# Modulation chunks moved from attention units to the output projection, with a later gate row

**Profile.** One profiled execution on the slowest core, in us unless ns is written; L12 is line 12 of the kernel. 1 busy time (PEld: TensorE's weight loads), 2 busy tenths in 40 slices (PEclk: granted clock), 3 DMA queues, 4 the chain that ended last, 5 costly groups with the idle time before them and its releaser, 6 DMA issues.

```text
span 1681.0 us, 22772 instructions
## 1 busy us (share of the span) xinstructions
PE 1556.0 (93%) x7868; PEld 795.2 (47%) x7868; DVE 866.8 (52%) x2815; ACT 346.2 (21%) x776; POOL 467.2 (28%) x437
## 2 busy tenths in 40 slices
PE   6999899899998999999979997988999999999996
PEld 2886345444344444444447853453444344444443
DVE  3789653544344444434266986455444444344432
ACT  2521433111111111111153224330111111111111
POOL 0340010233333233323114301104333333233320
PEclk9999999999999999999989998999999999999998
DMA  9422935799999999999732247239999999999993
GB/s 399 157 101 106 380 115 220 300 405 412 414 412 415 413 412 415 413 414 413 304 132 101 100 156 314 76 135 404 395 411 414 413 414 413 413 413 413 414 412 164
DMA packets 82516, 534.83 MB, mean 318 GB/s; under 512 B 15120, under 2 KB 18460, under 8 KB 26336
## 3 DMA queue, kind: packets, MB, share of 16 engines
q1 hardware_dynamic: 69344, 508.13, 74.6%
q0 software_dynamic: 13056, 25.22, 4.0%
HBM read 537.95 MB, written 5.80 MB: 323 GB/s over the span
## 4 chain that ended last, share of the span: by engine, by line
PE 67%; DMA 23%; DVE 5%; issue 2%; ACT 2%; SPq 1%; POOL 0%; DVEq 0%; ACTq 0%
PE PSB L986 24%; DMA RING<-in_exp_w_up 13%; PE PSB L999 9%; DMA WB<-in_exp_w_up 8%; PE PSB L893 5%; PE PSB L1033 3%; PE PSB L1034 3%; PE PSB L978 2%; PE PSB L720 2%; PE PSB L929 1%; PE PSB L956 1%; PE PSB L939 1%; PE PSB L930 1%; DMA RING<-in_wmod 1%; PE PSB L955 1%
## 5 line engine op out<-in xcount | busy, mean ns | idle before, releaser
L986 PE MATMUL PSB<-RING,EX 128*32 128x512 f32 (+2 forms) x1408 | 376.5, 607 | 28.7 <-DMA RING<-in_exp_w_up 15.7
L986 PE MATMUL PSB<-WB,EX 128*32 128x512 f32 (+2 forms) x1344 | 371.4, 597 | 18.5 <-DMA RING<-in_exp_w_up 10.5
L594 POOL DMA_INDIRECT XG<-h_rows,IDX x272 | 279.1, 1026 | 149.3 <-issue 72.8
L603 POOL TENSOR_SCALAR SCAT<-CST,LSTT 128x384 fp32r<-128x384 f32 x68 | 85.5, 1257 | 561.6 <-DVE IDX L1852 520.0
L999 PE MATMUL PSB<-RING,AT 128*32 128x512 f32 (+2 forms) x752 | 210.8, 597 | 0.0
L986 PEld LDWEIGHTS PSB<-RING,EX 128*32 128x32 f32 (+2 forms) x1408 | 116.7, 127 | 183.2 <-issue 183.2
L986 PEld LDWEIGHTS PSB<-WB,EX 128*32 128x32 f32 (+2 forms) x1344 | 114.6, 127 | 174.5 <-issue 174.5
L1928 DVE TENSOR_TENSOR YL<-PSB,YH 128x512 fp32r<-128x512 f32 x136 | 94.1, 692 | 189.0 <-ACT YH L1421 189.0
L999 PE MATMUL PSB<-WB,AT 128*32 128x512 f32 (+2 forms) x672 | 189.1, 597 | 0.0
L1844 DVE COPY LCOL<-PSB 128x6 f32<-128x6 f32 x68 | 11.2, 165 | 337.1 <-PE PSB L1017 288.4
L1033 PE MATMUL PSB<-YH,SCAT 128*128 128x512 f32 x408 | 171.7, 421 | 2.8 <-DVE YL L1928 2.8
(11 more groups left out here) (296 smaller groups left out, 1975.9 us busy)
## 6 DMA issues: line engine op xcount, KB each, us to landing
RING<-in_exp_w_gate SPq DMA_DIRECT2D x64, 1024.0 KB, 14.3
RING<-in_exp_w_up SPq DMA_DIRECT2D x64, 1024.0 KB, 17.8
WB<-in_exp_w_gate SPq DMA_DIRECT2D x64, 1024.0 KB, 14.6
WB<-in_exp_w_up SPq DMA_DIRECT2D x64, 1024.0 KB, 19.1
RING<-in_exp_w_down SPq DMA_DIRECT2D x64, 1024.0 KB, 18.4
WB<-in_exp_w_down SPq DMA_DIRECT2D x64, 1024.0 KB, 18.3
RING<-in_wmod SPq DMA_DIRECT2D x16, 2048.0 KB, 11.7
KSYS<-in_wmod SPq DMA_DIRECT2D x8, 2048.0 KB, 10.4
```

The source lines that it names most:

```text
L594: pool.indirect_dma_start(XG[:, s % 2, g * 256:(g + 1) * 256], None, h_quarters, bass.IndirectOffsetOnAxis(ap=IDX[:, s, g:g + 1], axis=0), ...
L603: nc.gpsimd.tensor_scalar(SCAT[:, s % 2, :], cst("iota"), LSTT[:, s:s + 1], None, ALU.is_equal).then_inc(p_scat, 1)
L986: mm = nc.tensor.matmul(PS[6][s0:s0 + w, :].rearrange("p (w f) -> p w f", w=2), e(k, s0, w), rawgu[n % NBUF][:, k], start=(k == 0), stop=( ...
```

**Timings so far.**

| | before |
|---|---|
| median of 3 executions | 1683.75 us (1681.57 to 1684.99) |
| span of the profiled execution | 1681.0 us |
| TensorE busy | 1556.0 us, 93% |
| VectorE busy | 866.8 us, 52% |
| ScalarE busy | 346.2 us, 21% |
| GpSimd busy | 467.2 us, 28% |
| moved by DMA | 534.83 MB, mean 318 GB/s |
| chain that ended last | TensorE 67%, DMA 23%, VectorE 5% |

**Task.**

```python
mod = cond @ p['w_mod'] + p['b_mod']              # (1024) @ (1024, 6144), two conditions
sh1, sc1, g1, sh2, sc2, g2 = jnp.split(mod[:, None, :], N_MOD, axis=-1)
h = rms_norm(x, p['g_pre_mix']) * (1.0 + sc1) + sh1
y, k, v = mixer(h, p, l, ctx_kv, ang)             # convolutions, attention, then @ w_out
x = x + g1 * rms_norm(y, p['g_post_mix'])
h = rms_norm(x, p['g_pre_ffn']) * (1.0 + sc2) + sh2
y = moe(h.reshape(B * L, D), p).reshape(B, L, D)  # 64 experts, 8 per token, and a shared one
x = x + g2 * rms_norm(y, p['g_post_ffn'])
```

**Patch.** Section 5 of each layer (its two last chunks, 10 and 11 or 22 and 23) is taken out of the attention units and multiplied behind the first and the second tile of the output projection. The other six chunks of the units stand in units 0, 1, 2, 4, 5 and 7. The sections form groups 0-1, 2-4, 5 with the next layer's 0-1, and, in layer 1, 2-4 and 5 alone. The gate row of the first residual is written and read in its old place; that of the second is computed after the first expert unit on VectorE, and written and read behind the weight loads of the third expert unit (s == 2) on the sync engine.

```diff
-        SECS = ((0, 2), (2, 6), (6, 8), (8, 12))
+        SECS = ((0, 2), (2, 5), (5, 8), (8, 11), (11, 12))
         def fill(l, i):
             first = 4 if l == 0 else 16
-            return first + i if i < 8 else None, 2 * l + 1 if i == 8 else None
+            j = (0, 1, 2, None, 3, 4, None, 5)[i] if i < 8 else None
+            return None if j is None else first + j, 2 * l + 1 if i == 8 else None
...
+            def gate_rows_out(l, r):
+
+                sp.wait_ge(d_mod, 9 * l + (5 if r == 0 else 9))
+                sp.dma_start(g_rows[l, r].rearrange("c (q k) -> q c k", k=KD), GC[:, r]).then_inc(g_out, 16)
+                sp.wait_ge(g_out, 16 * (2 * l + r + 1))
...
-                for i in range(3, NUN):
-                    if fill(l, i)[0] is not None:
-                        mod_in(fill(l, i)[0])
-                    if i == 7:
-                        sp.wait_ge(mod_used, 10 if l == 0 else 22)
-                        weight_in(l, "o1")
-                if l == 0:
-                    mod_in(12)
-                    mod_in(13)
-                sp.wait_ge(d_mod, 8 * (l + 1))
-                for r in range(2):
-                    sp.dma_start(g_rows[l, r].rearrange("c (q k) -> q c k", k=KD), GC[:, r]).then_inc(g_out, 16)
-                sp.wait_ge(g_out, 32 * (l + 1))
+                for j in range(first + 3, first + 8):
+                    mod_in(j)
+                sp.wait_ge(mod_used, first + 6)
+                weight_in(l, "o1")
+                gate_rows_out(l, 0)
                 gate_rows_in(l, 0)
                 if l == 0:
-                    mod_in(14)
-                    mod_in(15)
+                    for j in range(12, 16):
+                        mod_in(j)
...
                 for t in range(NT):
-                    if t == 2:
-                        sp.wait_ge(d_x, 6 * l + 3)
-                        gate_rows_in(l, 1)
                     sp.wait_ge(a_tk, 6 * l + 2 * t + 2)
...
+                    if s == 2:
+                        gate_rows_out(l, 1)
+                        sp.wait_ge(d_x, 6 * l + 3)
+                        gate_rows_in(l, 1)
                     if s == 2 and l + 1 < DEPTH:
...
                 w_out(l, 1, 0)
+                mod_chunk(10 if l == 0 else 22)
+                w_out(l, 1, 1)
+                mod_chunk(11 if l == 0 else 23)
+                to_features(l, 1, 0)
                 if l == 0:
                     mod_chunk(12)
-                w_out(l, 1, 1)
+                w_out(l, 2, 0)
                 if l == 0:
                     mod_chunk(13)
-                to_features(l, 1, 0)
-                w_out(l, 2, 0)
...
-                if l == 0:
-                    mod_columns(2)
+                mod_columns(2 * l + 2)
...
                     if s == 0:
                         excess(l)
+                        modulation(l, 5, 6, MODC)
+                        gates(1)
...
-                        modulation(l, 2, 6, MODC)
+                        modulation(l, 2, 5, MODC)
                         gates(0)
                         scale(1)
-                        gates(1)
```

More of the change, by code:

```diff
@@ L241, in build @@
         EX = HTF[:, 0:1536].rearrange("p (b c n) -> p b c n", b=2, c=2)
-        MROWS = (GROW[:, 0, :],) + (CO[:, :, :].rearrange("p a b -> p (a b)")[:, 0:DM],) * 3
+        MROWS = (GROW[:, 0, :],) + (CO[:, :, :].rearrange("p a b -> p (a b)")[:, 0:DM],) * 4
         SQ = QT[:, :, :].rearrange("p a b -> p (a b)")
@@ L263, in build @@
         SPECB = ((0, 2, 6), (1, 1, 1))
-        ROWB = (6, 6, 4, 6)
-        COLB = (6, 5, 4, 5)
+        ROWB = (6, 6, 4, 6, 4)
+        COLB = (6, 5, 4, 5, 4)
         YB = ((6, 0, 2), (0, 2, 4))
@@ L493, in _ @@
                 weight_in(l, "t2")
+                first = 4 if l == 0 else 16
                 tiles_done(l, 13)
-                mod_in(fill(l, 0)[0])
+                mod_in(first)
                 tiles_done(l, 16)
@@ L499, in _ @@
                 sp.wait_ge(pe_conv, 4 * (l + 1))
-                mod_in(fill(l, 1)[0])
+                mod_in(first + 1)
                 tiles_done(l, 19)
-                mod_in(fill(l, 2)[0])
+                mod_in(first + 2)
                 for c, out in ((1, "ok"), (2, "ov")):
@@ L1110, in mixture_pe @@
                 pe.wait_ge(d_cnt, l + 1)
-                pe.wait_ge(a_col, 3)
+                pe.wait_ge(a_col, 2 * l + 3)
                 nc.tensor.matmul(PS[4][:, 192:256], cst("mean"), SELS, start=True, stop=True)
@@ L1454, in mod_column @@
                 n = last - first
-                dst = MODR[:, 0:2] if g == 2 else MODC[:, first % 6:first % 6 + n]
-                sc.activation(dst.rearrange("p s k c -> p k s c"),
-                              PS[COLB[g]][:, 0:2 * KD * n].rearrange("p (k s c) -> p k s c", k=KD, s=n), ACT.Copy).then_inc(a_col, 1)
+                ps = PS[COLB[g]][:, 0:2 * KD * n].rearrange("p (k s c) -> p k s c", k=KD, s=n)
+                if g == 2:
+                    sc.activation(MODR[:, 0:2].rearrange("p s k c -> p k s c"), ps[:, :, 1:3], ACT.Copy)
+                    n = 1
+                sc.activation(MODC[:, first % 6:first % 6 + n].rearrange("p s k c -> p k s c"), ps[:, :, 0:n], ACT.Copy).then_inc(a_col, 1)
             def hidden(l, n):
@@ L1540, in _ @@
                     squares(l, 0, 2)
-                    act.wait_ge(d_mod, 8 * l + 3)
+                    act.wait_ge(d_mod, 9 * l + 3)
                     features(l, 0, 0)
@@ L1603, in _ @@
                         mod_column(g)
-                    if j is not None and j + 1 in (12, 24):
+                    if j in (9, 21):
                         mod_rows(GROUP[j // 2])
@@ L1619, in _ @@
                 y_squares(l, 0, 0)
-                act.wait_ge(d_mod, 8 * (l + 1))
+                act.wait_ge(d_mod, 9 * l + 7)
                 squares(l, 1, 0)
@@ L1628, in _ @@
                 features(l, 1, 1)
-                if l == 0:
-                    mod_rows(2)
+                mod_rows(2 * l + 2)
                 tokens(l, 1)
@@ L1633, in _ @@
                 squares(l, 1, 2)
-                if l == 0:
-                    mod_column(2)
+                mod_column(2 * l + 2)
                 features(l, 1, 2)
@@ L1969, in modulation @@
             def modulation(l, first, last, src):
-                dve.wait_ge(a_col, {(0, 2): 1, (0, 6): 2, (1, 2): 3, (1, 6): 4}[l, last])
+                dve.wait_ge(a_col, {(0, 2): 1, (0, 5): 2, (0, 6): 3, (1, 2): 3, (1, 5): 4, (1, 6): 5}[l, last])
                 do(v.tensor_tensor(MODC[:, first:last].rearrange("p s k c -> p (s k) c"),
```

**Predicted.** Attention was taken as bound by chunk loads and VectorE's softmax chain, projection as hardly waiting, experts by DMA (413 GB/s). Chunks -1.7 us plus gate row 8 us gave about +6 us: 1689 us, range 1680 to 1696.

**Effect.** Run time stayed within half a per cent, up by 0.41%.

The changed kernel takes 1689.8 us (median of 5, 1688.55 to 1692.44) against 1683.75 us before (now the median of 5, 1681.09 to 1685.08): ratio 1.0041, 95% interval 1.0023 to 1.0060. It is slower by 0.4%, which is small but clear of the noise. The profiled execution is the slowest of the five (1692.44 us).

What follows compares the result with a forecast made beforehand.

Steps and rivals of the forecast that it cites:

- the sum: Whole kernel: -1.7 us for the moved chunks and 8 us for the late gate row, about +6 us.
- the moved chunks: Attention and output projection, both layers: 2 x (3.9 - 5) us plus 0.5 us for an extra pass, -1.7 us.
- the row: Expert stage: gate row written and read back behind the third unit's weight loads, 4.5 plus 3.5 us, together 8 us.
- The row's two parts: Expert stage: reading 1024 KB on a full DMA, 2.5 us per layer, and queues dry while the sync engine waits.
- The dry time: Expert stage: sync engine waits for the small store, so queues run dry for about its 1.6 us landing and more.
- 5 us per layer: Attention: with the fourth unit's chunk gone, the fifth unit's work comes 5.1 us earlier; 5 us gained per layer.
- the two chunks: Output projection: the moved chunks come back in full between tiles, 2 x 1.93 = 3.9 us per layer.
- the extra pass that turns rows into columns: Second layer: an added pass, counted at 0.5 us.
- The way to the other side: Attention gains 8 us per layer, gate row finds a gap between loads at 1 us per layer: about 1678 us.

**Why the prediction was right.**

**Main cause.** The change makes the kernel slower because the second residual's gate row is now stored, waited for and read back in the expert stage, where the DMA is full for most of the time. With that one thing added to the kernel before, and no chunk moved, it took 1693.55 us, ratio 1.0052 (+8.8 us). With the rest of the change kept and the read put behind the last weight load it took 1679.8 us, ratio 0.9987. The whole change: 1.0041.

**The forecast of 1689 us, +6 us of the sum.** Measured were 1689.8 us. The sum was made of two terms, -1.7 us for the moved chunks and +8 us for the row. The row alone cost +8.8 us (interval 5.9 to 11.6). For the chunks, the kernel with the row's read at the end gave -2.2 us (-4.4 to 0), which also holds whatever the row's leaving its old place is worth; the whole change less the row alone gives 6.9 - 8.8 = -1.9 us. Both terms fit, though the interval of the smaller one reaches to 0.

**The row's two parts.** The prediction gave 2.5 us per layer to the 1024 KB that are read, and for the rest of its 4.5 and 3.5 us the queues running dry. The expert stages grew by 4.9 and 3.5 us. With the store issued but waited for three units later, at which point the read still meets a full DMA, the kernel took 1684.98 us (+2.4 us): 4.5 us above the kernel with the read at the end, so the bytes cost about 2.3 us per layer, and 4.5 us below the change, so the wait costs about as much. In the traces of the same kernels the expert stages differ by 6.3 us for the bytes and 3.6 for the wait. Both parts are there; their sizes are uncertain by a few us.

**A size that was read off the wrong stretch.** The dry time was put at the store's landing of 1.6 us and a little more. That 1.6 us was measured where the DMA was nearly idle. Behind the queued weights the 8 KB store took 7.8 us to land, the sync engine stood from 351.47 to 359.30 us, and the DMA engines ran at 102 GB/s for 4.5 us, which is worth 3.4 us. The total stayed near, as the next weight load went out at 361.42 us where it had gone at 358.72 anyway: only 2.7 us later. The hole is longer than that because a load of 1050 KB (the next layer's PR), which had filled that stretch before, now stood behind the wait as well. In the second layer there is no such load, and the DMA fell to 115 GB/s at that place before the change too; the hole, worth 2.2 us before, was worth 3.1 us after. The prediction took the DMA as full in both layers (413 GB/s) and gave no reason for the smaller 3.5 us of the second; this hole is one. That the total came out so near is partly luck. The Trainium skill, page "DMA: Bandwidth & Descriptors", section "Queues, rings and completion order", says that a semaphore increment is a strongly ordered write that lands only after every earlier write of the same DMA engine; by that rule the completion of the small store waits for the weights issued before it on the engines that it shares with them, and the trace agrees: 7.8 us in the stage, 1.6 us in the quiet stretch.

**The moved chunks.** The prediction read 5 us per layer from the wait of 2.91 us for a chunk and the unit behind it. From the first score product to the first unbroken run of projection tiles the attention took 63.6 us after and 69.6 before in layer 0 (170.01 to 233.61, 170.16 to 239.74), and 63.9 against 71.2 in layer 1: gains of 6.0 and 7.3 us. The step that missed is on the other side, in the second layer. From those tiles to the first expert load it took 55.4 us before and 61.8 after, +6.3 us, where 3.9 for the two chunks and 0.5 for the extra pass that turns rows into columns were counted. The pass takes 1.90 us and fills an idle stretch of 1.67 us, as assumed, but right behind it the clock granted to TensorE was 0.57 from 1115 to 1119 us, where 1113 to 1117 had 1.00 before, and the next four products took 3.44 us against 1.94. The pass does not decide that: in the kernel with the row's read at the end, where TensorE has the same program, they took 1.96 us. The pass and those products, in the changed kernel and in that one:

```profile
1113.03 1.90 PE L702 MATMUL PSB<-FOLD,CO 128*128 128x2 f32 x16
1114.79 3.44 PE L987 MATMUL PSB<-RING,HT 128*128 128x512 f32 x4
```

```profile
1104.56 1.90 PE L704 MATMUL PSB<-FOLD,CO 128*128 128x2 f32 x16
1106.32 1.96 PE L989 MATMUL PSB<-RING,HT 128*128 128x512 f32 x4
```

There the same stretch took 60.5 us, 5.0 more than before: the moved work cost 0.6 us more than counted, and the other 1.3 us of the changed kernel's trace went with the lower clock. In the first layer the tail grew by 3.6 us, so that the expert loads began 2.5 us earlier (302.97 against 305.48), yet the shared expert's buffer came free at the same time (325.81 against 325.86). TensorE ran there at a mean granted clock of 0.82, before 0.88, from 300 to 326 us. So part of the gain in attention was lost behind it. Outside the two expert stages the trace after is in all 1.2 us longer than the one before, where the timed runs have the chunks at about -2 us; but the kernel with only the row late, whose chunks stand where they stood, is 3.8 us longer there. Differences of that size between two single traces are thus no measure of the moved chunks, and what lies behind them stays open. The larger gain in attention and the larger loss behind it partly cancel, which is luck too.

**The way to the other side.** It was said that a large gain in attention, 8 us per layer, and a gap for the gate row would give 1678 us. Attention came close to it in the second layer (7.3 us). In the first layer the DMA has no gap at that place (344 GB/s or more in every 1 us slice from 345 to 385 us before). In the second layer it has one, worth 2.2 us, but the read went out only at 1188.73 us, when the hole that begins at 1186 us after the change was already open for over 2 us, and that layer's stage grew by 3.5 us.

**What to carry to other kernels.**

An engine that issues the loads of a DMA-bound stage should not wait for a DMA there: in this kernel a small transfer landed only when what was queued ahead of it was done (7.8 us for 8 KB), and by then the DMA engines had fallen to 88, 17 and 0 GB/s. Issue the store early, and put the wait and the dependent read where the engine has nothing left to issue, behind the last load (1679.8 against 1689.8 us here). The wait itself has to stay: the Trainium skill, page "DMA: Bandwidth & Descriptors", section "Two DMAs through the same engine are not ordered", says that a read of what an earlier DMA wrote needs the first one's completion semaphore even on the same queue; no run here shows a case without it. And a transfer that costs nothing on an idle DMA costs its bytes on a full one: 1 MB was worth about 2.3 us per layer by the timed runs. Look at the place in each layer for itself: the same wait fell on a full DMA in the first layer and on one that already ran dry in the second.

**What the hardware showed that was not expected.**

- The landing time of the same 8 KB store was 1.6 us in a quiet stretch and 7.6 to 8.6 us behind queued expert weights, over both layers of the four kernels that had it there. In two of them (7.6, 8.2, 8.4 and 7.9 us) nothing was held up by it.
- The same four products took 3.44 us in one kernel and 1.96 us in another with the same TensorE program, both behind the same pass of small ones (16 instructions, 128x2); in the slow case the granted clock was 0.57 over 4 us. What lowered it there is not shown. A clock of 0.5 is the lower of TensorE's two levels, 1.2 GHz of 2.4.
- A DMA hole of 4.5 us showed no idle TensorE inside it; between 380 and 420 us TensorE was busy for 35.42 us, before for all 40.00. Its first wait for weights (2.21 us) ended at 395.36 us, over 30 us behind the hole.
